# Value tiles spread over the head periods, eight of them in the key steps, z 0 in the key chain, rotation on VectorE alone

## The edit

Eight instead of four value tiles are accumulated in the key steps, two in each PSUM bank, and the last two of pair 0 and z 0 follow the queries of head 0. The value tiles of pairs 1 to 3 become fillers of the periods 1 to 7 by the table `FILL`, and the ring of value tiles grows from 15 to 18; z 1 and z 2 move to period 3. The rows of c and c_ctx are loaded once each and spread over the partitions by TensorE instead of by a broadcast DMA. In the key steps VectorE takes both sums of the shift (the context's was GpSimd's and ScalarE's) and the modulation of x (was ScalarE's). The window's modulation goes from GpSimd to ScalarE, the cosine product of the keys from GpSimd to VectorE, the sum of the rotation ahead of the query rotation. The core of the diff:

```diff
 PAIR = 2 * DV
-VHALF = KEYT // 2
-VRING = 3 * VHALF
+AT_RING = 5
+STEP_TILES = 8
+STEP_BANKS = (0, 1, 6, 7)
+VRING = 18
+FILL = {1: [("v", 1, 0, 2), ("v", 1, 2, 1), ("v", 1, 3, 1)],
+        2: [("v", 1, 4, 2), ("v", 1, 6, 1), ("v", 1, 7, 1)],
+        3: [("v", 1, 8, 2), ("z", 1), ("z", 2)],
+        4: [("v", 2, 0, 2), ("v", 2, 2, 2), ("v", 2, 4, 1)],
+        5: [("v", 2, 5, 2), ("v", 2, 7, 2), ("v", 2, 9, 1)],
+        6: [("v", 3, 0, 2), ("v", 3, 2, 2), ("v", 3, 4, 1)],
+        7: [("v", 3, 5, 2), ("v", 3, 7, 2), ("v", 3, 9, 1)]}
+FILL_BANKS = (6, 5, 6)
+V_FIRST = {1: 1, 2: 4, 3: 6}
+V_GROUPS = [("v", 0, 2 * n, 2) for n in range(5)] + [job for h in sorted(FILL) for job in FILL[h] if job[0] == "v"]
...
-    order.append(("q", 0))
+    order += [("q", 0), ("z", 0)]
     for h in range(1, HEADS):
         order += [("mod", n) for n in late_mods(h)]
-        if h == 1:
-            order.append(("z", 0))
         order.append(("q", h))
-        if h == 1:
-            order += [("z", t) for t in range(1, EARLY_Z)]
+        order += [job for job in FILL[h] if job[0] == "z"]
...
         sp.dma_start(c_cols[:], io["c_cols"]).then_inc(c_in, 16)
+        for n in range(2):
+            sp.dma_start(rows[n], io["c_rows"][n:n + 1, :]).then_inc(row_in, 16)
         for kt in range(KT):
             load_unit(("first", kt, 1))
             if kt == 0:
-                for row, name, came in ((row_c, "c", row_in), (row_ctx, "c_ctx", ctx_in)):
-                    sp.dma_start(row, io[name].partition_broadcast(P).rearrange("p a n -> p (a n)")
-                                 ).then_inc(came, 16)
+                sp.dma_start(keep.vec[:], io["vec"]).then_inc(const_in, 16)
             load_unit(("first", kt, 0))
-            if kt == 0:
-                sp.dma_start(keep.vec[:], io["vec"]).then_inc(const_in, 16)
-                load_kv(("k", 0))
-            if kt in (1, 3):
-                load_kv(("v", 0, kt // 2))
             if kt >= XS:
                 sp.wait_ge(h_lo_done, kt - XS + 1)
             sp.dma_start(xs[:, kt % XS, :], io["x_t"][kt]).then_inc(x_in[kt % XS], 16)
...
+            if kt == 0:
+                load_kv(("k", 0))
+                load_kv(("v", 0, 0))
+            if kt == 2:
+                load_kv(("v", 0, 1))
...
         load_kv(("k", 1))
+        load_kv(("v", 1, 0))
         sp.dma_start(rope[:], io["rope"]).then_inc(rope_in, 16)
         sp.dma_start(rope_q[:], io["rope_q"]).then_inc(rope_in, 16)
+        load_unit(("z", 0))
         for h in range(1, HEADS):
             for n in late_mods(h):
...
+                if h == 1 and n == late_mods(h)[0] + 2:
+                    load_kv(("v", 1, 1))
+                if n == late_mods(h)[0] + (4 if h == 1 else 2) and h < HEADS - 1:
                     load_kv(("k", h + 1))
                 load_unit(("mod", n))
...
+            for job in FILL[h]:
+                if job[0] == "z":
+                    load_unit(job)
+            for p, first in V_FIRST.items():
+                if first == h + 1:
+                    for half in range(2):
+                        load_kv(("v", p, half))
...
-        def key_step(kt):
+        def key_step(kt, h=0):
             w = slice(kt * P, (kt + 1) * P)
-            for part, (wt, h) in enumerate(((wk_hi, h_hi), (wk_hi, h_lo), (wk_lo, h_hi))):
+            for part, (wt, hs) in enumerate(((wk_hi, h_hi), (wk_hi, h_lo), (wk_lo, h_hi))):
+                if h > 0 and kt == 0 and part == 2:
+                    pe.wait_ge(kv_lo, at_kv[("k", h)] + 1)
                 for bank, at, n in ((3, 0, BANK), (4, BANK, BANK), (5, L, LC)):
-                    last = nc.tensor.matmul(ps[:, bank, 0:n], wt[:, w], h[:, kt, at:at + n],
+                    last = nc.tensor.matmul(ps[:, bank, 0:n], wt[:, w], hs[:, kt, at:at + n],
                                             start=(kt == 0 and part == 0), stop=(kt == KT - 1 and part == 2))
...
-                    pe.wait_ge(v_copied, 3)
+                    pe.wait_ge(v_copied, 5)
             last_head = g == HEADS - 1
             if last_head and s == 1:
                 pe.wait_ge(q_copied, HEADS)
-                pe.wait_ge(v_copied, 3 * HEADS - 1)
+                wait_filled(pe, FILL[g][1])
...
@@ -418,18 +454,11 @@
                 pe.wait_ge(z_done, HEADS - 1)
             product_v(g, 0)
             transposes(g, 2)
-            if g % 2 == 0:
-                pe.wait_ge(v_copied, 3 * (g + 1) + 1)
             product_v(g, 1)
             transposes(g, 3)
             if late is not None:
                 late()
-            if g % 2 == 0:
-                pe.wait_ge(v_copied, 3 * (g + 1) + 2)
             product_v(g, 2)
-            if g % 2 == 0:
-                pe.wait_ge(v_copied, 3 * (g + 1) + 3)
             product_v(g, 3)
...
-        def values(h, f):
-            p, half = h // 2, h % 2
-            bank, tiles = (6, 5, 6)[f], ((0, 1), (2, 3), (4,))[f]
-            if f == 0 and half == 0:
+        def fill(h, f):
+            job, bank = FILL[h][f], FILL_BANKS[f]
+            if f == 1:
+                pe.wait_ge(q_copied, h + 1)
+            elif f == 2:
+                wait_filled(pe, FILL[h][0])
+            elif h == 1:
+                pe.wait_ge(z_done, 1)
+            else:
+                wait_filled(pe, FILL[h - 1][2])
+            if job[0] == "z":
+                window_product(ps[:, bank, 0:WIN], job, h_win).then_inc(z_ready, 1)
+                return
+            _, p, tile, n = job
+            if tile == 0:
                 pe.wait_ge(kv_lo, at_kv[("v", p, 1)] + 1)
-            if f == 0 and h == 2:
-                pe.wait_ge(z_done, EARLY_Z)
-            if f == 1:
-                pe.wait_ge(q_copied, h + 1 if h > 1 else 1)
-            else:
-                pe.wait_ge(v_copied, 3 * h + (1 if f == 2 else 0))
-            for n, tile in enumerate(tiles):
+            for j in range(n):
                 for kt in range(KT):
-                    last = value_step(kt, half * VHALF + tile, ps[:, bank, n * PAIR:(n + 1) * PAIR])
+                    last = value_step(kt, tile + j, ps[:, bank, j * PAIR:(j + 1) * PAIR])
             last.then_inc(v_ready, 1)
...
+        def spread_row(n):
+            for half in range(2):
+                last = nc.tensor.matmul(ps[:, STEP_BANKS[2 * n + half], :], ones, rows[n][:, half * BANK:(half + 1) * BANK],
+                                        start=True, stop=True)
+            last.then_inc(row_spread, 1)
+        def early_value(kt, tile):
+            bank, at = STEP_BANKS[tile // 2], tile % 2 * PAIR
+            cols = slice(kt % 4 * PAIR, (kt % 4 + 1) * PAIR)
+            tok = slice(tile * P, (tile + 1) * P)
+            for part, (h, w) in enumerate(((h_hi, wv_hi), (h_hi, wv_lo), (h_lo, wv_hi))):
+                last = nc.tensor.matmul(ps[:, bank, at:at + PAIR], h[:, kt, tok], w[:, kt // 4, cols],
+                                        start=(kt == 0 and part == 0 and tile % 2 == 0),
+                                        stop=(kt == KT - 1 and part == 2 and tile % 2 == 1), skip_group_check=True)
+            return last
+        pe.wait_ge(set_done, 1)
+        pe.wait_ge(row_in, 32)
+        for n in range(2):
+            spread_row(n)
         pe.wait_ge(c_done, 1)
         scale(0)
+        scale(1)
         for kt in range(KT):
-            for ahead in ((1, 2) if kt == 0 else (kt + 2,)):
-                if ahead < KT:
-                    pe.wait_ge(mod_ready, 2 * ahead - 1)
-                    scale(ahead)
             pe.wait_ge(h_hi_done, kt + 1)
             pe.wait_ge(h_lo_done, kt + 1)
             if kt == 0:
                 pe.wait_ge(kv_lo, 1)
             last = key_step(kt)
             if kt == KT - 1:
                 last.then_inc(k_ready, 1)
+            if kt + 2 < KT:
+                scale(kt + 2)
+            if kt == 0:
+                pe.wait_ge(row_done, 2)
             if kt % 4 == 0:
                 pe.wait_ge(kv_lo, kt // 4 + 2)
-            for tile in range(VHALF - 1):
-                value_step(kt, tile, ps[:, value_banks[tile], 0:PAIR])
-        pe.wait_ge(mod_ready, 2 * KT)
...
+        last.then_inc(v_ready, 4)
+        pe.wait_ge(set_done, 5)
         queries(0)
-        for f in range(3):
-            values(1, f)
+        pe.wait_ge(mod_scale, KT)
+        for n, tile in enumerate(range(STEP_TILES, KEYT)):
+            for kt in range(KT):
+                last = value_step(kt, tile, ps[:, 2, n * PAIR:(n + 1) * PAIR])
+        last.then_inc(v_ready, 1)
+        pe.wait_ge(v_copied, 3)
+        window_product(ps[:, 6, 0:WIN], ("z", 0), h_win).then_inc(z_ready, 1)
         for h in range(1, HEADS):
             g = h - 1
...
@@ -511,19 +565,16 @@
                     mean(g - 1)
                 if s == 0:
-                    pe.wait_ge(kv_lo, at_kv[("k", h)] + 1)
+                    pe.wait_ge(kv_hi, at_kv[("k", h)] + 1)
                     pe.wait_ge(q_copied, h)
-                    pe.wait_ge(v_copied, 3 * g + 2 if g > 0 else 5)
```

(212 more changed lines are left out.)

88 lines of the change are left out of this document (38 added, 50 removed).

## The computation

```python
shift, scale, gate = split(silu(c) @ mod_w + mod_b)       # c of the latents, c_ctx of the context
h  = x * (1 + scale) + shift                              # (1024, 1024)
hc = ctx * (1 + cscale) + cshift                          # (256, 1024)
q, k, v, z = h @ w_q, h @ w_k, h @ w_v, h @ w_z           # 8 heads, dk = 2 x 64, dv = 128; q and k get RoPE
kc, vc = hc @ w_k, hc @ w_v                               # context keys (no RoPE) and values
p = softmax(q @ k_all.T / 8)                              # two maps for every head, 1280 keys
o = (p[0] - lam * p[1]) @ v_all
y = (rms_norm(o) * subln_g * (1 - lambda_init) * silu(z)) @ w_out
```

## Where the time went without the edit

| | before |
|---|---|
| time, median of 3 runs | 524.23 us (523.69 to 524.74) |
| profiled execution: time, span of the slowest core | 524.84 us, 523.1 us |
| spans of the eight cores | 518.7 to 523.1 us |
| busy: PE, DVE, ACT, POOL | 478.5, 335.5, 258.3, 165.3 us |
| granted TensorE clock, mean of the slowest core | 0.924 |
| DMA moved | 73.09 MB, mean 140 GB/s |

### Its profile

One profiled execution on the slowest core, in us unless ns is written; L12 is line 12 of the kernel. 1 busy time (PEld: TensorE's weight loads), 2 busy tenths in 40 slices (PEclk: granted clock), 3 DMA queues, 4 the chain that ended last, 5 costly groups with the idle time before them and its releaser, 6 DMA issues.

```text
span 523.1 us, 8072 instructions; the slowest of 8 cores (518.7 to 523.1 us)
## 1 busy us (share of the span) xinstructions
PE 478.5 (91%) x3204; PEld 445.9 (85%) x3204; DVE 335.5 (64%) x448; ACT 258.3 (49%) x476; POOL 165.3 (32%) x118
## 2 busy tenths in 40 slices
PE   2397999995999999999999999999998979999993
PEld 2386999885889889889979989989988969999992
DVE  1266665578677677787777786674571552677954
ACT  2656843253633524723723643543564845566642
POOL 2657270113334015045015054113013025654123
PEclk9998989997888999998999998999997978889998
DMA  7987981244095020376020456120195545756501
GB/s 253 334 275 245 290 289 40 81 122 121 2 269 173 2 80 13 111 208 234 1 80 2 122 145 218 41 81 0 52 273 180 179 145 158 198 168 199 164 2 40
DMA packets 21205, 73.09 MB, mean 140 GB/s; under 512 B 2736, under 2 KB 4144, under 8 KB 21040
## 3 DMA queue, kind: packets, MB, share of 16 engines
q1 hardware_dynamic: 21168, 72.58, 45.0%
HBM read 72.05 MB, written 0.52 MB: 139 GB/s over the span
## 4 chain that ended last, share of the span: by engine, by line
PE 81%; DVE 5%; DMA 4%; issue 4%; ACT 2%; POOL 2%; SPq 1%; POOLq 0%; DVEq 0%; ACTq 0%
PE keep_ps L328 22%; PE keep_ps L319 21%; PE keep_ps L1147 15%; PE keep_ps L368 7%; PE keep_ps L336 6%; PE keep_ps L400 4%; DMA at_unit<-in_w_scale 2%; DMA at_unit<-in_w_shift 2%; PE keep_ps L389 2%; PE keep_ps L1235 1%; PE keep_ps L470 1%; PE keep_ps L1150 1%; DVE cf_conv L1579 1%; POOL at_straight L766 1%; DVE at_q_raw L870 0%
## 5 line engine op out<-in xcount | busy, mean ns | idle before, releaser
L328 PE MATMUL keep_ps<-at_wv_hi,at_h_hi 128*128 128x256 f32 x320 | 93.4, 292 | 0.0
L328 PE MATMUL keep_ps<-at_wv_lo,at_h_hi 128*128 128x256 f32 x320 | 92.1, 288 | 0.0
L328 PE MATMUL keep_ps<-at_wv_hi,at_h_lo 128*128 128x256 f32 x320 | 92.1, 288 | 0.0
L619 ACT ACTIVATE at_prob<-keep_ps,at_peak 79x1280 f32<-79x1280 f32 x32 | 42.4, 1326 | 83.0 <-DVE at_peak L820 47.5
L745 POOL TENSOR_SCALAR at_prob<-at_prob,at_weight 79x1280 f32<-79x1280 f32 x16 | 21.4, 1335 | 170.5 <-DVE at_weight L829 170.1
L820 DVE TENSOR_REDUCE at_peak<-keep_ps 79x1 f32<-79x1280 f32 x32 | 47.5, 1485 | 41.2 <-PE keep_ps L368 41.2
L328 PEld LDWEIGHTS keep_ps<-at_wv_hi,at_h_hi 128*128 128x128 f32 x320 | 63.5, 199 | 0.7
L328 PEld LDWEIGHTS keep_ps<-at_wv_hi,at_h_lo 128*128 128x128 f32 x320 | 64.0, 200 | 0.0
L328 PEld LDWEIGHTS keep_ps<-at_wv_lo,at_h_hi 128*128 128x128 f32 x320 | 63.5, 198 | 0.0
L1147 PE MATMUL keep_ps<-cf_h,cf_unit 128*128 128x158 f32 (+1 forms) x384 | 57.1, 313 | 3.7 <-ACT cf_h L1323 3.7
L1147 PEld LDWEIGHTS keep_ps<-cf_h,cf_unit 128*128 128x128 f32 x384 | 55.9, 211 | 3.9 <-issue 3.9
(11 more groups left out here) (187 smaller groups left out, 914.1 us busy)
## 6 DMA issues: line engine op xcount, KB each, us to landing
cf_unit<-in_w_f SPq DMA_DIRECT2D x40, 512.0 KB, 4.5
at_unit<-in_mod_t SPq DMA_DIRECT2D x32, 512.0 KB, 8.1
at_unit<-in_w_f SPq DMA_DIRECT2D x16, 512.0 KB, 4.6
st_xs<-in_x_t SPq DMA_DIRECT2D x8, 640.0 KB, 9.2
at_unit<-in_w_scale SPq DMA_DIRECT2D x8, 512.0 KB, 10.1
at_unit<-in_w_shift SPq DMA_DIRECT2D x8, 512.0 KB, 9.9
at_kv_raw<-in_w_k SPq DMA_DIRECT2D x8, 512.0 KB, 9.1
at_kv_raw<-in_w_v SPq DMA_DIRECT2D x8, 512.0 KB, 5.9
```

Source lines behind the costliest of these rows:

```text
L328: last = nc.tensor.matmul(out, h[:, kt, tok], w[:, kt // 4, cols], start=(kt == 0 and part == 0), stop=(kt == KT - 1 and part == 2))
L619: nc.scalar.activation(prob_of(g, s), score_banks(g, s), ACT.Exp, bias=peak[0:QROWS, s:s + 1], accum_out=total[0:QROWS, s:s + 1]).then_inc ...
```

## Forecast, written ahead of the run

TensorE was taken to bound the kernel from the second head on, so time could come only from its waits in the first head's key steps and period; 8 - 2 + 7.8 - 1, near 13 us, gave 511.0 us, range 502.0 to 520.0.

## Measured

Run time went down by 0.56%.

The changed kernel took 522.28 us (median of 11 runs: ten of 519.05 to 523.63 and one of 535.82) against 524.85 us of the kernel before in the same rounds: ratio 0.9944, 95% interval 0.9924 to 0.9964. That is 2.6 to 2.9 us saved where 13 were forecast. In the profiled executions the spans of the eight cores have a mean of 517.1 us after and 520.6 before.

A forecast was written before the change was run, and what follows sets the result against it.

The forecast's parts named there:

- 8 - 2 + 7.8 - 1: Whole kernel: 8 us less behind the key steps, 2 back as a wait, 7.8 first-head waits closed, 1 lost in third head.
- the last key step would end where it did: End of the key steps: assumed unchanged despite the added value tiles and VectorE work.
- 5.5 us a step: Key steps: VectorE's context sums and modulation estimated at about 5.5 us a step, about the pace of the loads.
- The one way named by which the kernel would be slower: Key steps: doubled VectorE work sets their pace, 8 us a step; with an uncovered rotation 529 us; slower given 0.09.
- some 11 us of value work: Key steps: eight value tiles instead of four add some 11 us to a stage said to have more idle time.
- Behind the key steps: After the last key step: about 8 us less value work, about 2 us back as a wait under the key rotation.
- The first head: First head's period: four value tiles replace three z tiles and query products shorten; 7.8 us of waits should close.
- third head: Third head: keeps only two tiles and two z, about 1 us lost.

## Afterwards

### Why the prediction was wrong in its size and right in its direction

**The main cause.** The forecast of 511 us rested on a sum of 8 - 2 + 7.8 - 1, near 13 us, and on the sentence that the last key step would end where it did. That step failed: the key steps ended at 78.4 us instead of 70.0 (start of the first key copy, mean of eight cores), 8.4 us that stood in no term. VectorE holds them. It took on the context's shift sum and the modulation of the input, and it forms the low part of a step at once, so that in every step it stands 1.34 us for ScalarE's high part: 6.87 us a step, in which neither TensorE nor a load delays it. With four instead of eight value tiles in the steps their end did not move (78.5 us). With only VectorE's order changed, so that it waits for the scale sums only once, at the start, and 3.7 instead of 10.7 us in all for the high parts, the key copy came at 73.1 us with eight tiles and at 70.5 with four. Of the 8.4 us, then, VectorE's order gives back 5.3 with the eight tiles in place, and the tiles are 2.6 of the rest. As the kernel with the new order and four tiles leaves all the added work on VectorE and still ends the key steps within 0.5 us of the kernel before, the loss came from the order of that work and the waits in it, not from its amount.

**How the estimate missed.** I had put VectorE at 5.5 us a step, from the time of its instructions, and that is what it works: 6.87 less the 1.34 it waits, and 5.48 us from step to step in the run with the other order and four tiles. A sum of durations has no place for the wait of an engine for what a neighbour makes of its own result. In three of the first four steps the sum that runs beside GpSimd's subtraction takes 1.6 to 2.0 us more. The one way named by which the kernel would be slower, VectorE's work setting the pace of the steps, is close to what happened: VectorE did set it, at 6.87 us a step and not at the 8 assumed, but by its waits and not by its doubled work.

**The idle that could not be filled.** I argued that some 11 us of value work enter a stage with more idle time than this. TensorE's 17.6 us of waits for scale weights, three of them, were over at 24.7 us on the profiled core, before the first modulated input was complete (25.3 us), and a value tile needs that input; so only the steps themselves could take the work. They could, because VectorE's pace left TensorE room: the four more tiles cost nothing there and brought the first scores 6 us forward (95.0 instead of 101.0 us). With VectorE's order changed they are no longer free, at 2.6 us, and bring the first scores 4.1 us forward (89.0 instead of 93.1).

**Behind the key steps** 8 us less work and 2 us of wait were forecast, 6 in all; from the key copy to the first scores it is 16.6 us instead of 22.2, 5.6 in all. This held in its sum. The wait under the key rotation was 3.3 us and not 2, and 2.0 of them were GpSimd's: its subtraction for the next key weights starts as the key subtractions end, and one query subtraction of VectorE took 2.34 us beside three of 0.32. With GpSimd held back until after the queries the wait was 1.2 us. The Trainium skill, "SBUF — State Buffer", section "Summary: rules for kernel authors", says that of a VectorE operation with two SBUF inputs and a GpSimd operation that reads SBUF the second one to issue is blocked until the first is done; the trace agrees, as the query subtraction, from 91.88 to 94.22 us, ends just after GpSimd's 2.47 us from 91.58 us on.

**The first head** was to give 7.8 us by closing its waits. They closed: none of them is left in the period after, and the query products fell from 2.1 and 2.5 us to 0.32. Only the first of these had run beside GpSimd's cosine product, though; the second ran beside its subtraction for the next key weights, which is still there and now lies beside a query subtraction (2.40 us instead of 0.32). The price of the **third head**, put at 1 us, was 4.4: waits of 2.2 us for ScalarE's copy and 2.2 for VectorE's, with two tiles and two z as the only fillers. GpSimd's subtraction has a part in it: held back behind the queries, the second wait disappeared, though 2.5 to 4.9 us came up in the following period, so the full price of the short fillers is not settled. Over all heads the gain was 6.5 us (from first to last scores), near the 6.8 that 7.8 - 1 gives, but not by those terms: about 8.3 us of waits closed, one z tile of about 2.5 us left the heads, and 4.4 us of waits opened; the agreement is in good part luck.

**The sum as measured**, in means over eight cores: 2.8 us lost before the first scores where 6 were to be gained, 6.5 gained in the heads, 0.2 lost after them: 3.5 us, 2.6 in the median time of the slowest core. Of the shortfall of some 10 us almost 9 lie before the first scores.

### What to carry to other kernels

Idle time is capacity only for work whose inputs exist by then: before work is moved into a wait, ask what the work itself waits for. When an engine is given more steps of a pipeline, add its waits for its neighbours to its durations, and form what depends on a neighbour one step later; then draw the loop through the other engines, since moving one instruction behind another's wait can close a new loop of the same length.

### What the runs showed of the hardware

After the wait of 3.3 us before the first scores TensorE ran slowly on some cores. On the profiled core six score matmuls took 2.39 us instead of 1.17 in the kernel before, twice as long: the lower of the two levels, 1.2 instead of 2.4 GHz. Eighteen key matmuls behind them took 5.01 us instead of 3.47. The granted clock was 0.70 there from 92 to 97 us and 0.68 from 97 to 103, and the two together cost 2.8 us beside the wait itself. The wait does not always bring this: on another core of the same execution, after the same 3.3 us, the six score matmuls took 1.2 us, with a granted clock of 1.00 from 92 to 103 us.

Four matmuls (eight passes) that spread two rows over the partitions took 7.2 us at the start of the kernel, 0.9 us a pass, longer than anything else that TensorE did before the first input was ready.
